# Attention with transposed scores: both heads of a pair in one exponential and one addition

## The chip, the cores and the metric

The kernel runs on one core of a Trainium2 chip. The metric is device time in microseconds (us): the median over runs of one execution each. TensorE (PE in the profile; PEld is its weight load), VectorE (DVE), ScalarE (ACT), GpSimd (POOL) and SyncE (SP, which issues the DMAs) run side by side and wait for each other by semaphores.

## The reference

One layer of an encoder: a linear projection, then side by side an RWKV-7 scan in both directions (half of the width) and grouped-query attention (the other half), an output projection, and a feed-forward block. Two sequences of 512 and 1024 tokens are computed, each with the same 16 meta tokens in front. The change concerns the attention: 8 query heads, 2 key/value heads (query heads 0 to 3 use the first), 64 channels a head, every query of a sequence against all its keys and the 16 meta tokens.

```python
def attend_block(qb, k, v):
    s = jnp.einsum('bqhgd,bkhd->bhgqk', qb, k) * (HEAD_DIM ** -0.5)
    pr = jax.nn.softmax(s, axis=-1)
    return jnp.einsum('bhgqk,bkhd->bqhgd', pr, v)

mix = jnp.concatenate([y_rwkv, y_attn], axis=-1) @ lp['w_out']
```

The result must be close to float32. TensorE multiplies plain float32 (F32), or a cheaper form (F32R, fp32r in rows): where the kernel uses the latter, it splits each operand into a high part of reduced precision and the low rest, and adds three products (high x high, high x low, low x high).

## The kernel before

`build` (L2371) runs the stages one after the other, with a barrier of all engines between them: `project` (layer norm and transposes), `columns` (RWKV projections), `qkv` (attention projections, norm and rotary), `attend`, `scan`, `mixout` (output projection and layer norm) and `ffn`. Each stage writes a program for every engine; the engines' programs are lists in a fixed order, and `wait_ge` holds an engine until a semaphore has reached a count. Between stages the data lie in DRAM (`scratch_...`). There are 12 real tiles of 128 tokens (0 to 3 the short sequence, 4 to 11 the long one) and one tile with the meta tokens.

`qkv`: for each tile 48 split matmuls, then on VectorE the norm and the rotary embedding. The product with the cosine is written by L744 and L745 (heads 0 to 3 and 4 to 7) and L746 (keys), interleaving query heads of the two groups; GpSimd makes the sine part (`qk_turned`, L677) at the same time, and L749, L750 add it.

`attend` (L783 on): keys are transposed once (L994). Then, for each tile of 128 queries: the queries are transposed (L1009), the meta scores of all heads computed (L1016), and for each of the 8 heads in turn
- L1025: scores of 128 queries against 512 or 1024 keys, plain F32, 64 rows of weights, into one of two pairs of PSUM banks (`at_S`)
- L952, L955: VectorE takes the maximum over the keys and joins it with that of the meta scores
- L904: ScalarE takes the exponential with the negated maximum as bias, and sums it
- L1035: TensorE transposes the probabilities in 128x128 blocks into `at_PT`; L985 (VectorE) and L908 (ScalarE) copy them back
- L1050: values, for each key tile the 128 queries as two halves of 64 weight columns, the values as 64 moving columns.

TensorE's order runs one head ahead: scores of head h+1, values of head h-1, transposes of head h. At the tile's end the meta probabilities are transposed (L1073) and their values added (L1075), VectorE inverts the sums (L971) and scales (L977), and SP stores the tile to `scratch_mix`.

`mixout`: for each tile GpSimd and VectorE combine the scan's results (L1967 to L1983) into the left half of `mo_mix`; SP loads the right half from `scratch_mix` (L1860). TensorE transposes all eight blocks (L2047), ScalarE makes the high part (L1945), VectorE the low part (L1988), TensorE multiplies (L2059, 48 split matmuls), and residual and layer norm follow (L1998 to L2017, on GpSimd L1924). In the engines' orders the turn stands two tiles ahead of the product.

## Time and profile before

| | us |
|---|---|
| three runs | 3246.21, 3257.13, 3258.13 |
| median | 3257.13 |
| the profiled execution | 3271.64 |
| its span, first to last instruction | 3269.9 |
| mean granted clock of TensorE in it | 0.905 of full speed |

The page gives each engine's busy time and its share of the span, the span in 40 slices with the clock that was granted to TensorE, and the costliest groups of instructions by line. One matmul of plain F32 is recorded as two instructions, one of F32R as one. A recorded length of a matmul includes the time that its result needs to come out, so that neighbours overlap in the records; the distance of two starts is its price in a row of many. A busy TensorE may be one at half clock.

### The profile page before, as it was taken

The page shows a single profiled execution, that of the slowest core. Times are in us where ns is not written, and L with a number is a line of the kernel's source. Part 1 is how long each engine was busy: PE and PEld are TensorE (multiplying, and loading weights), DVE is VectorE, ACT ScalarE, POOL GpSimd, SP SyncE. Part 2 cuts the span into 40 slices and gives each one's busy share as a digit, 9 for nine tenths or more (in the row PEclk, how much of TensorE's full clock was granted, in tenths as well). Part 3 has the DMA queues.
Part 4 walks back from the last instruction along what each step waited for, and adds up shares of the span by engine and source line. Part 5 has one row for each costly group of instructions (what it writes and reads, how often), then busy time and mean ns, then how long its engine had stood idle before and what let it go on. Part 6 is the DMA issues. An engine that isn't in the chain of part 4 may idle for free. (4 is left out here: it accounts for less than half of the span.)

```text
span 3269.9 us, 61289 instructions
## 1 busy us (share of the span) xinstructions
PE 2796.8 (86%) x25620; PEld 2385.6 (73%) x25620; DVE 1426.5 (44%) x2337; ACT 794.1 (24%) x1439; POOL 763.8 (23%) x448
## 2 busy tenths in 40 slices
PE   2699887999999688888888298799999939999996
PEld 1588775555565588888887176699999939999995
DVE  5245355334444466665563366323223252232334
ACT  2112110223333233333332111221211122111121
POOL 3215033000000211111111355222222132232222
PEclk9999988558889789999998599799999969999998
DMA  4223121000000211111110443522122042222210
GB/s 148 67 66 95 55 80 66 14 14 14 13 6 8 73 43 52 53 51 52 52 42 19 143 139 104 157 61 73 51 64 71 7 149 71 64 64 64 64 38 39
DMA packets 206890, 204.66 MB, mean 63 GB/s; under 512 B 17286, under 2 KB 168966, under 8 KB 206698
## 3 DMA queue, kind: packets, MB, share of 16 engines
q1 hardware_dynamic: 206698, 201.82, 20.2%
q8 instruction: 154, 2.52, 0.3%
q14 instruction: 38, 0.31, 0.0%
HBM read 154.60 MB, written 47.18 MB: 62 GB/s over the span
## 5 line engine op out<-in xcount | busy, mean ns | idle before, releaser
L2184 POOL TENSOR_TENSOR ff_w_lo<-ff_w,ff_w_hi 128x1024 fp32r<-128x1024 f32 x132 | 313.7, 2400 | 755.2 <-ACT ff_w_hi L2211 565.4
L2344 PE MATMUL ff_gu<-ff_x_hi,ff_w_hi 128*128 128x384 f32 x1408 | 472.2, 335 | 2.8 <-DVE ff_x_lo L2264 2.8
L2344 PE MATMUL ff_gu<-ff_x_lo,ff_w_hi 128*128 128x384 f32 x1408 | 471.7, 335 | 0.0
L2344 PE MATMUL ff_gu<-ff_x_hi,ff_w_lo 128*128 128x384 f32 x1408 | 471.7, 335 | 0.0
L2275 DVE SCALAR_TENSOR_TENSOR ff_th<-ff_th,ff_gu 128x384 f32<-128x384 f32 x88 | 48.8, 555 | 581.2 <-ACT ff_th L2224 581.2
L2344 PEld LDWEIGHTS ff_gu<-ff_x_hi,ff_w_hi 128*128 128x128 f32 x1408 | 265.4, 188 | 4.4 <-DVE ff_x_lo L2264 3.6
L2344 PEld LDWEIGHTS ff_gu<-ff_x_hi,ff_w_lo 128*128 128x128 f32 x1408 | 265.4, 188 | 0.8
L2344 PEld LDWEIGHTS ff_gu<-ff_x_lo,ff_w_hi 128*128 128x128 f32 x1408 | 265.3, 188 | 0.0
L2289 DVE TENSOR_TENSOR ff_y<-ff_dn,ff_y 128x512 f32<-128x512 f32 x264 | 180.3, 690 | 136.5 <-PE ff_dn L2357 136.3
L1025 PE MATMUL at_S<-at_kT,at_qT 64*128 64x512 f32 x320 | 210.4, 778 | 0.8 <-DVE at_qT L933 0.8
L2357 PE MATMUL ff_dn<-ff_w_hi,ff_a_lo 128*128 128x512 f32 x528 | 205.8, 390 | 0.0
L2357 PE MATMUL ff_dn<-ff_w_lo,ff_a_hi 128*128 128x512 f32 x528 | 205.8, 390 | 0.0
L2357 PE MATMUL ff_dn<-ff_w_hi,ff_a_hi 128*128 128x512 f32 x528 | 205.4, 389 | 0.0
L1640 PE MATMUL sc_lb<-sc_X,sc_G 64*64 64x64 f32 x4000 | 161.6, 240 | 28.0 <-DVE sc_X L1543 27.7
L1050 PEld LDWEIGHTS at_O<-at_kv,at_probsT 128*64 128x64 f32 x2560 | 103.0, 165 | 103.4 <-issue 69.3
L1640 PEld LDWEIGHTS sc_lb<-sc_X,sc_G 64*64 64x64 f32 x4000 | 147.6, 153 | 38.5 <-DVE sc_X L1543 32.5
L2224 ACT ACTIVATE ff_th<-ff_gu 128x384 f32<-128x384 f32 x88 | 43.3, 492 | 505.0 <-PE ff_gu L2344 505.0
L952 DVE TENSOR_REDUCE at_top<-at_S 128x1 f32<-128x1024 f32 (+1 forms) x96 | 100.3, 1045 | 120.5 <-PE at_S L1025 118.9
L547 PE MATMUL co_mm<-h_hi,co_w_hi 128*128 128x512 f32 x312 | 133.9, 429 | 13.2 <-POOL co_w_lo L402 13.2
L1649 PE MATMUL sc_lb<-sc_XT,sc_Y 64*64 64x64 f32 x4000 | 141.9, 223 | 3.2 <-DVE sc_Y L1533 2.5
L1649 PEld LDWEIGHTS sc_lb<-sc_XT,sc_Y 64*64 64x64 f32 x4000 | 128.6, 138 | 14.6 <-DVE sc_Y L1533 5.4
L547 PE MATMUL co_mm<-h_lo,co_w_hi 128*128 128x512 f32 x312 | 132.9, 426 | 0.0
(244 smaller groups left out, 5102.4 us busy)
## 6 DMA issues: line engine op xcount, KB each, us to landing
ff_w<-in_w_ffn_in SPq DMA_DIRECT2D x88, 512.0 KB, 5.0
ff_w<-in_w_ffn_out SPq DMA_DIRECT2D x44, 512.0 KB, 3.8
sc_x<-scratch_chT SPq DMA_DIRECT2D x72, 256.0 KB, 3.3
pj_x<-in_x SPq DMA_DIRECT2D x13, 512.0 KB, 3.6
co_w<-in_w_in SPq DMA_DIRECT2D x13, 512.0 KB, 5.8
scratch_chT<-co_sh SPq DMA_DIRECT2D x8, 785.0 KB, 4.3
scratch_scan<-sc_out SPq DMA_DIRECT2D x24, 260.0 KB, 2.5
mo_sc<-scratch_scan SPq DMA_DIRECT2D x24, 260.0 KB, 2.9
```

Of the source, the lines that this page charges most:

```text
L547: last = nc.tensor.matmul(mm[:, g, :], w[:, m % 2, k, :], x[:, k, g * 512:(g + 1) * 512], start=(j == 0), stop=(j == len(parts) - 1))
L952: v = step.inc(nc.vector.tensor_reduce(top[:, h % 2:h % 2 + 1], S[:, h % 2].rearrange("p b c -> p (b c)")[:, 0:n * P], AX.X, ALU.max))
L1025: last = nc.tensor.matmul(S[:, h % 2, b, :], qT[rows(h), q, h % 4, :], kT[rows(h), c:c + 512], start=True, stop=True)
L1050: last = nc.tensor.matmul(O[c * 64:c * 64 + 64, h * HEAD:(h + 1) * HEAD], probsT[:, h % 2, at:at + P // 2], kv[:, first + k, P + g * HEAD: ...
L1640: last = nc.tensor.matmul(lb[half(c), s, half(h)], G[half(c), un.ring, c, h, half(c)], X[half(c), s, half(h)], start=True, stop=True)
L1649: last = nc.tensor.matmul(lb[half(c), s, half(h)], Y[half(c), s, l - 1, half(h)], XT[half(c), un.ring, half(h)], start=True, stop=True)
L2184: nc.gpsimd.tensor_tensor(w_lo[:, q, x, :], w[:, q, x, :], w_hi[:, q, x, :].bitcast(F32), ALU.subtract).then_inc(done, 1)
L2224: nc.scalar.activation(th[:, :], gu[:, g, 0, 0:GRP], ACT.Tanh, scale=0.5).then_inc(th_done, 1)
L2275: v = step.inc(nc.vector.scalar_tensor_tensor(out=th[:, :], in0=th[:, :], scalar=1.0, in1=gu[:, g, 0, 0:GRP], op0=ALU.add, op1=ALU.mult))
L2289: nc.vector.tensor_tensor(y[:, t, c], dn[:, n % 4, :], y[:, t, c], ALU.add).then_inc(y_added, 1)
L2344: last = nc.tensor.matmul(gu[:, g, m, 0:GRP], ww[:, q, m, k * P:(k + 1) * P], xx[:, k, g * GRP:(g + 1) * GRP], start=(j == 0), stop=(j == ...
L2357: last = nc.tensor.matmul(dn[:, n % 4, :], aa[:, q, t * P:(t + 1) * P], ww[:, q, 2, c], start=(j == 0), stop=(j == len(parts) - 1))
```

## The change

The attention is rewritten so that scores come out transposed, keys in partitions and queries in columns: the exponential can then be used as moving operand of the value product without a transposition.

- The work is cut in 12 units, each two heads (a pair) by 512 queries. Units 0 to 3 are the short sequence's four pairs, 4 to 11 the long one's two query groups.
- Queries and keys are split in high and low parts and stacked: `K1` holds the keys' high part twice, `Q1` the queries' high and low part, `K2`, `Q2` the keys' low and the queries' high part. So two F32R matmuls give a full score. `Q2` has two rows more, which hold the negated maximum of each query (high and low part) against rows of ones in `K2`: the maximum is subtracted by the matmul itself.
- The maxima come from a second, untransposed computation of the scores, in chunks of 264 (short) or 348 (long) columns for 128 queries and a head (`score`, `most_of`), one unit ahead, spread over the steps of the unit before it. VectorE reduces each chunk, and `negate`, `row` and `rows` bring the maxima into `Q2`.
- A step of the main loop: transposed scores of both heads for one tile of 128 keys (step 0: the 16 meta keys) into the two banks of `at_ST`, one exponential over both banks, one addition of both heads' probabilities to `acc` on GpSimd (not for the meta tokens, whose probabilities start the sum), and values for both heads, plain F32, into the two halves of `at_O`'s partitions.
- At a unit's end `total` sums `acc` over the partitions by a matmul with ones, VectorE inverts the sums (`invert`, two halves) and multiplies (`finish`). The result is transposed and goes to `scratch_oT`.
- `qkv` writes the query heads in their natural order, with one product and one addition for all ten heads.
- `mixout` loads its attention half transposed (`aT`), so that only four blocks a tile are transposed; the high and low parts of the other four are made from SBUF.

```diff
@@ qkv @@
-                    nc.vector.tensor_tensor(y[:, 0], x[:, 0], c.broadcast_to([P, 4, HEAD]), ALU.mult)
-                    nc.vector.tensor_tensor(y[:, 1], x[:, 1], c.broadcast_to([P, 4, HEAD]), ALU.mult)
-                    v = step.inc(nc.vector.tensor_tensor(heads(out[:, q, 512:NQK]), heads(normed[:, q, 512:NQK]), c.broadcast_to([P, 2, HEAD]), ALU.mult))
+                    v = step.inc(nc.vector.tensor_tensor(heads(out[:, q, 0:NQK]), heads(normed[:, q, :]), c.broadcast_to([P, 10, HEAD]), ALU.mult))
...
@@ attend, GpSimd @@
+                for u in range(ATT_UNITS):
+                    wait(pool, total_done, u - 1)
+                    for i in range(1, steps(u)):
+                        pool.wait_ge(exp_done, step0(u) + i + 1)
...
+                        nc.gpsimd.tensor_tensor(acc[:, u % 2, :, :], prob[:, :, at % ROOM, :],
+                                                prob_meta[:, u % 2, :, :] if i == 1 else acc[:, u % 2, :, :], ALU.add).then_inc(acc_done, 1)
@@ attend, ScalarE @@
+                def exp(u, i):
+                    act.wait_ge(st_done, item(u, i, 1) + 1)
...
+                        nc.scalar.activation(prob[:, :, n % ROOM, :], ST[:, :, :], ACT.Exp, scale=SCALE).then_inc(exp_done, 1)
@@ attend, VectorE @@
+                def most_of(s, c):
...
+                    nc.vector.tensor_reduce(top[:, s % 2, c // len(starts), c % len(starts):c % len(starts) + 1], S[:, n % 2, 0:unit_keys(s)[2]],
+                                            AX.X, ALU.max).then_inc(s_read, 1)
+                def invert(u, x):
+                    dve.wait_ge(total_done, u + 1)
...
+                    nc.vector.reciprocal(inv[:, cols], R[:, cols]).then_inc(inv_done, 1)
...
+                    for i in walk(s):
+                        if s >= 2 and i == (2 if main else 0):
+                            invert(s - 2, 0)
+                        for part in range(3):
+                            for c in share(s, i, part):
+                                most_of(s, c)
+                            if s >= 2 and i == (2 if main else 0) and part == 0:
+                                invert(s - 2, 1)
+                            if s >= 2 and i == (2 if main else 0) and part == 1:
+                                finish(s - 2)
+                        if s < 8 and i == (1 if main else 0):
+                            split(4 + s)
+                        if s < ATT_UNITS and i == (tiles(u) - 1 if main else 0):
+                            negate(s)
@@ attend, TensorE @@
+                def score(s, c):
...
+                    wait(pe, s_read, n - 1)
+                    cols = slice(th // 2 * P, (th // 2 + 1) * P)
+                    nc.tensor.matmul(S[:, n % 2, 0:width], Q1[:, group, head, cols], K1[:, g, at:at + width], start=True, stop=False)
+                    nc.tensor.matmul(S[:, n % 2, 0:width], Q2[0:HEAD, group, head, cols], K2[0:HEAD, g, at:at + width], start=False, stop=True).then_inc(s_done, 1)
+                def score_t(u, i, h):
...
+                    wait(pe, exp_done, step0(u) + i)
+                    nc.tensor.matmul(ST[0:m, h, :], K1[:, g, keys], Q1[:, group, head, :], start=True, stop=False)
+                    nc.tensor.matmul(ST[0:m, h, :], K2[0:HEAD + 2, g, keys], Q2[0:HEAD + 2, group, head, :], start=False, stop=True).then_inc(st_done, 1)
+                def value(u, i):
...
+                    for h in range(2):
...
+                        last = nc.tensor.matmul(O[h * HEAD:(h + 1) * HEAD, u % 2, :], v, p, start=(i == 0), stop=(i == n))
...
+                    for i in walk(s):
+                        final = i == walk(s)[-1]
+                        if main:
+                            score_t(u, i, 0)
+                        for c in share(s, i, 0):
+                            score(s, c)
+                        if main:
+                            score_t(u, i, 1)
+                        for c in share(s, i, 1):
+                            score(s, c)
+                        if main and final and s < ATT_UNITS:
+                            row(s, 0)
+                        if main and i > 0:
+                            value(u, i - 1)
+                        for c in share(s, i, 2):
+                            score(s, c)
+                        if s >= 2 and i == (1 if main else 0):
+                            total(s - 2)
+                        if s < 8 and main and i in (2, 3):
+                            turn(4 + s, i - 2)
+                        if main and final and s < ATT_UNITS:
+                            row(s, 1)
+                    if main:
+                        value(u, tiles(u))
@@ mixout @@
-                    sp.dma_start(mix[:, q, RW:D], d["mix"][rows, RW:D]).then_inc(in_loaded[q], 16)
+                    sp.dma_start(aT[:, q, :, :], d["oT"].rearrange("(k p) t -> p k t", p=P)[:, :, rows]).then_inc(in_loaded[q], 16)
...
+                    dve.wait_ge(hi_done, 2 * t + 1)
+                    wait(dve, product_done, t - 1)
+                    nc.vector.tensor_tensor(m_lo[:, q, 4:8, :], aT[:, q, :, :], m_hi[:, q, 4:8, :].bitcast(F32), ALU.subtract).then_inc(lo_done, 1)
```

## Rows read from the trace of the kernel before

**Rows 1.** The page: busy shares, and the granted clock in 40 slices.
```profile
PE 2796.8 (86%) x25620; PEld 2385.6 (73%) x25620; DVE 1426.5 (44%) x2337; ACT 794.1 (24%) x1439; POOL 763.8 (23%) x448
PEclk9999988558889789999998599799999969999998
```

**Rows 2.** Windows of the attention: length, busy us (instructions) by engine, clock, DMA share, GB/s.
```profile
556.00:562.00 6.00, 3.67 (x17) 3.06 (x17) 3.24 (x7) 0.00 (x0) 0.00 (x0) 0.72 0.17 62
562.00:718.00 156.00, 145.12 (x789) 80.16 (x789) 58.26 (x140) 36.81 (x102) 0.00 (x0) 0.59 0.05 16
718.00:1064.00 346.00, 318.65 (x2907) 200.54 (x2908) 153.89 (x255) 110.42 (x198) 0.00 (x0) 0.86 0.03 10
1064.00:1069.00 5.00, 0.69 (x2) 0.00 (x0) 0.69 (x1) 0.00 (x0) 0.26 (x1) 0.90 0.14 54
```

**Rows 3.** Groups by line and shape, 535 to 1072: busy us, mean ns; idle before.
```profile
L1025 PE MATMUL at_S<-at_kT,at_qT 64*128 64x512 f32 x320 | 210.4, 778 | 0.8 <-DVE at_qT L933 0.8
L1050 PE MATMUL at_O<-at_kv,at_probsT 128*64 128x64 f32 x2560 | 117.5, 255 | 17.2 <-ACT at_probsT L908 17.0
L1035 PE MATMUL at_PT<-at_ident,at_probs 128*128 128x128 f32 x640 | 115.4, 332 | 16.3 <-ACT at_probs L904 16.3
L952 DVE TENSOR_REDUCE at_top<-at_S 128x1 f32<-128x1024 f32 x64 | 78.2, 1222 | 86.1 <-PE at_S L1025 84.8
L904 ACT ACTIVATE at_probs<-at_S,at_neg_top 128x1024 f32<-128x1024 f32 x64 | 71.0, 1110 | 67.1 <-DVE at_neg_top L955 67.1
L908 ACT ACTIVATE at_probsT<-at_PT 128x512 f32<-128x512 f32 x64 | 38.2, 597 | 175.5 <-PE at_PT L1035 175.5
L952 DVE TENSOR_REDUCE at_top<-at_S 128x1 f32<-128x512 f32 x32 | 22.1, 690 | 34.4 <-PE at_S L1025 34.1
L971 DVE RECIPROCAL at_inv<-at_m_sum 128x8 f32<-128x8 f32 x12 | 2.4, 203 | 0.4
```

**Rows 4.** Timeline of TensorE in a long tile: start, length, what.
```profile
762.86 1.09 PE L1035 MATMUL at_PT<-at_ident,at_probs 128*128 128x128 f32 x8 [1.71 <-ACT at_probs L904]
...
775.12 1.98 PE L1025 MATMUL at_S<-at_kT,at_qT 64*128 64x512 f32 x4
777.03 1.15 PE L1050 MATMUL at_O<-at_kv,at_probsT 128*64 128x64 f32 x32
778.11 1.09 PE L1035 MATMUL at_PT<-at_ident,at_probs 128*128 128x128 f32 x8
779.13 1.98 PE L1025 MATMUL at_S<-at_kT,at_qT 64*128 64x512 f32 x4
```

**Rows 5.** Timeline of TensorE in a short tile at half clock.
```profile
645.38 2.07 PE L1025 MATMUL at_S<-at_kT,at_qT 64*128 64x512 f32 x2
647.39 1.12 PE L1050 MATMUL at_O<-at_kv,at_probsT 128*64 128x64 f32 x16
648.44 1.12 PE L1035 MATMUL at_PT<-at_ident,at_probs 128*128 128x128 f32 x4
649.48 2.07 PE L1025 MATMUL at_S<-at_kT,at_qT 64*128 64x512 f32 x2
```

**Rows 6.** Windows, line L2357 alone (512 columns), then L2344 alone (384).
```profile
2240.00:2330.00 90.00, 33.05 (x144) 27.00 (x144) 1.00 0.21 58
...
2240.00:2330.00 90.00, 57.60 (x332) 57.33 (x331) 1.00 0.21 58
```

**Rows 7.** Groups of VectorE, then of GpSimd, whole span.
```profile
L745 DVE TENSOR_TENSOR qk_out<-qk_normed,qk_cos 128x256 f32<-128x256 f32 x13 | 14.3, 1097 | 0.0
L744 DVE TENSOR_TENSOR qk_out<-qk_normed,qk_cos 128x256 f32<-128x256 f32 x13 | 5.5, 426 | 1.6
...
L1924 POOL TENSOR_TENSOR mo_x<-mo_x,mo_bias 128x1024 f32<-128x1024 f32 x12 | 28.7, 2392 | 11.2 <-DVE mo_x L2017 11.2
```

**Rows 8.** Timeline of TensorE in mixout: transposes of two tiles that follow each other.
```profile
1935.95 1.09 PE L2047 MATMUL mo_tp<-mo_ident,mo_mix 128*128 128x128 f32 x8
...
1951.27 1.09 PE L2047 MATMUL mo_tp<-mo_ident,mo_mix 128*128 128x128 f32 x8
```

## What the change should do to the time

> **What bounds the kernel now.** I read the page's busy shares and the clock row first [rows 1]: TensorE is busy 86% of the span, twice as much as any other engine, and its granted clock is 1.00 through most of the feed-forward half but falls to about half in slices 8 to 10, where the attention stands. Then the stretches of the attention [rows 2]. Keys and values have landed at 556; the four 128-query tiles of the short sequence take 562 to 718, 39 us each, at a mean clock of 0.59; the eight tiles of the long one take 718 to 1064, 43 us each, at 0.86. TensorE is busy 93% and 92% of these, so it sets the pace. From 556 to 1069, where the next stage begins, are 513 us. This is the part that the change rewrites.
>
> The groups of instructions say what TensorE does there [rows 3]: scores 210 us, values 118 us, and transposes of probabilities 115 us. The timeline of a long tile at full clock [rows 4] shows the period of one head: 4 score instructions (two plain f32 matmuls of 512 columns, each recorded as two) from 775.12 to 777.03, 32 value instructions to 778.11, eight transposes to 779.13: 4.01 us. In a short tile at half clock the period is 4.10 us for half the keys, and TensorE has no gap in it [rows 5]: it is slow by its clock, not by waiting.
>
> **Prices of TensorE.** Two rows of the feed-forward stage, at clock 1.00 and without gap, give the split (f32r) form [rows 6]: 33.05 / 144 = 0.230 us for 512 columns, 57.60 / 332 = 0.174 us for 384. A line through both gives 0.158 us for 348 and 0.121 for 264. Plain f32 costs 1.91 / 4 = 0.478 us for each recorded instruction of 512 columns, 0.96 a matmul; 128 columns cost 1.02 / 8 = 0.128 [rows 4].
>
> The new value product is a plain f32 matmul of 512 columns for each head, 64 columns of weights wide, one into partitions 0 to 63 and one into 64 to 127. The old one has such halves too, and there 32 instructions of 64 columns took 1.08 us, 0.034 each [rows 4], less than the 0.478 x 64/512 = 0.060 that the long ones would give: neighbouring halves overlap. In the old order (first half twice, other half twice) the steady pace is two instructions at a time. A lone pair in that order can overlap only its middle two, so I take three slots, 3 x 0.478 = 1.43 us a pair; the ends are two slots, 0.96, and four, 1.91.
>
> **The attention, part by part.** There are 12 units (a pair of heads by 512 queries): 4 short ones with 4 key tiles and the meta tokens (5 steps), 8 long ones with 8 key tiles (9 steps). At full clock a long unit costs TensorE:
> - transposed scores, 4 split matmuls a step: 36 x 0.230 = 8.3 us
> - untransposed scores for the row maxima: 24 chunks of two: 48 x 0.158 = 7.6
> - values, one pair a step: 9 x 1.43 = 12.9; column sums, one pair: 1.4
> - the maxima as rows: 16 instructions of 128 columns, 2.05; eight query transposes 1.0
>
> That is 33.3 us. A short one costs 20 x 0.230 + 32 x 0.121 + 6 x 1.43 + 3.05 = 20.1. Twelve units: 8 x 33.3 + 4 x 20.1 = 347; less 4 for unit 0's chunks, which run before the loop, and 4 for four units without query transposes: 339 us. The 640 probability transposes are gone.
>
> Clock: half of this time is the split form, which held 1.00 (the 2.4 GHz level) [rows 6]; the other half, values, sums and row products, is plain f32. The old tiles lost their clock after a boundary at which TensorE stood idle 1.71 us [rows 4]; the new loop should have no stall above 1.3 us. I take 0.95, between 0.86 [rows 2] and 1.00: 339 / 0.95 = 357 us.
> What the skill adds: the Trainium skill, TensorE: Matmul & The Clock Gate, section Part 4: PE-mode transpose, says that transposes do not count as a busy TensorE. The stretch of half clock without a gap agrees as far as it goes, a quarter of it being transposes [rows 5]; by this rule the clock would rise towards 1.00 and the 18 us for it fall away.
>
> Handoffs. One exponential covers both heads, 128x1024: 1.11 us [rows 3], about 1.3 with both handoffs. TensorE's next transposed score waits for it, because the two banks of at_ST are one pair with no second buffer. Between stand two chunks and a value pair, 2 x 0.32 + 1.43 = 2.1 us: covered by 0.8. If values overlapped fully (0.96) it would be covered still, by 0.3. After the meta step no value pair is there: stall 0.7 us a unit. The addition of both heads on GpSimd, 128x1024, costs 2.39 us [rows 7] in a step of 3.3: covered.
>
> VectorE: a maximum over n columns costs 158 + 1.04 n ns (690 for 512, 1222 for 1024) [rows 3], so 0.52 for 348, three a step: covered. But its queue also holds, at steps 1 and 2, a query split (two operands in SBUF) and two reciprocals of 256 columns, and the chunks queue behind these; TensorE may be two chunks ahead, then waits. The split can be held up by GpSimd's addition: L745 took 1097 ns where its twin L744 took 426 [rows 7]. The only reciprocal in the trace is 203 ns for 8 columns [rows 3]: less the fixed 158, 5.6 ns a column, so 256 cost 1.6 us; the low end is a plain pass, 0.42. Two reciprocals, the final product 0.7, three maxima 1.6 make 5.5 us in a step of 3.3: about 1.4 us of stall after the buffers are used, and as much again after the split. I take 0.7 + 2.8 = 3.5 us a unit, 42 in all; ends 0.7 (covered) and 8 (nothing covered).
> The Trainium skill, VectorE: DVE Perf Modes, section First, the fixed hardware budget, says that the reciprocal is an iterative divide with a repeat count of 8. As an estimate from it that is 256 x 8 / 0.96 GHz = 2.1 us each; it would add 1 us a unit, 12 us in all. No row has one so long.
>
> Before the loop: k_hi is four copies of 832 columns on ScalarE, 3.5 us by its rate (1.11 for 1024, 0.60 for 512), k_lo 1.9; six rounds of eight transposes at half clock, 6 x 2.1 + 0.5 = 13; eight query halves, each with two 512-column copies, 8 x 1.2 and two splits, 11.2; 16 chunks of 264 for unit 0 at VectorE's 0.5, 8; fifth query tile, maxima and rows 6.7. Together 44 us, where the old stage has 6 (556 to 562) [rows 2]. Full clock and overlap could bring it to 30. Tail: last addition 2.4, sums 1.4, reciprocals 3.2, product and store 2: 9 us, 5 before.
>
> Sum: 44 + 357 + 42 + 9 = 452 against 513: 61 us less.
>
> **The other edits.** In qkv three products and two additions become one of each. TensorE has no gap there, so only the last tile's tail counts: nothing, at most 1 us either way, as the one product stands beside the same GpSimd work as L744 to L746. In mixout four of eight transposes a tile go (0.5 us), but one low part is now computed from two SBUF operands right when GpSimd runs its 2.39 us addition [rows 7]. Tiles are 15.3 us apart there [rows 8], above TensorE's 48 x 0.230 + 2: the chain over VectorE and GpSimd decides. It may grow by up to 1.4 us a tile where it decides. Between -6 and +17 us; I take +8 (six tiles). The transposed load in pieces of 512 bytes is prefetched two tiles ahead: nothing, 3 us at the stage's start if not. The result's store on SP's queue stands behind query loads that wait for splits already done: nothing.
>
> **How the numbers follow.** The profiled execution took 3271.6 us, its span is 3269.9. -61 + 8 = -53 gives 3218.6 for that execution; it lies 14.5 above the median of the three runs, 3257.1, and by the same -53 I predict 3204 us. Cases:
> - Forecast, 0.52: 3165 to 3240.
> - Rival A, everything overlaps, 0.15: values 0.96 a pair (104 pairs, -49) and 0.7 to 1 us of stalls (-30): about 3125. For it: old values overlap in pairs. Against: the long pair's order.
> - Rival B, VectorE's queue or the clock eats it, 0.17: stalls of 8 us a unit (+54) give 3258; values not overlapping (+50) 3254; clock 0.86 as in the old long tiles (339/0.86 = 394, +37) 3241. For it: the reciprocal has hardly a row. GpSimd's addition stretched to 3.3 us by held-up ports belongs here.
> - Rival C, slower, 0.16: the plain f32 half of the new TensorE time holds the clock down, as it stayed at half without a gap in the short tiles. At 0.59: 339 / 0.59 = 575, +218, stalls hidden, -42: 3380. It decides from a mean clock of 0.80 down (339/0.80 = 424, +67, which gives 3271). Against it: the tiles got their clock back in the same mix, and now half is split form.
>
> About 0.5% (3241 to 3273) is what a measurement of this kernel can tell from no change. Faster: 0.52 + 0.15 + 0.02 of B = 0.69. Same: 0.15. Slower: 0.16. The range leaves out C and the far end of A: 3120 to 3275.
>
> **What would show it.** Probability transposes gone; split matmuls of 512 columns 0.23 us apart; a value pair in 1.4 us; a long step about 3.3 us and a long unit about 38; the clock of the loop above 0.9; TensorE's waits in the loop mostly for VectorE's maxima at steps 1 and 2, none long for the exponential; 44 us from the landing of keys to the first exponential; mixout up to 1.4 us a tile slower. I am wrong if the mean clock is below 0.85, if reciprocals take over 2 us each, or if TensorE waits in every step.

## The result, and the profile after

| | before | after |
|---|---|---|
| median of four runs, us | 3257.63 | 3348.31 |
| lowest and highest | 3246.21 to 3276.62 | 3341.20 to 3373.74 |
| the profiled execution | 3271.64 | 3349.7 |
| its span | 3269.9 | 3347.9 |

The ratio is 1.0286, with a 95% interval from 1.0214 to 1.0359: the change makes the kernel slower by about 2.9%. The forecast was 3204 us with a range from 3120 to 3275; it was wrong in its sign.

Where the 78.0 us between the two spans lie shows when each stage begins, read from the first load that it issues on SP's queue. This table also holds the experiments of the next section; "clock" is the mean granted clock in the attention's main loop (603 to 1050 of before, 603 to 1066 of after, the same part in the others). The stages are those of one profiled execution each.

Each ratio below is against runs of before on the same chip (medians of 3249.37 to 3258.53 us). One of the four executions of x1_own_sem, 3336.81 us, was a slow one at a lower granted clock; the others took 3278.68, 3289.82 and 3319.14 us, so that its median says little and its stages are what is read below.

| kernel | median us | profiled span | attention | its clock | scan | mixout | ffn |
|---|---|---|---|---|---|---|---|
| before | 3257.63 | 3269.9 | 520.2 | 0.78 | 735.9 | 243.6 | 1221.7 |
| after | 3348.31 | 3347.9 | 536.5 | 0.80 | 737.2 | 304.8 | 1221.6 |
| x1_own_sem | 3304.48 | 3276.7 | 519.6 | 0.84 | 738.4 | 250.0 | 1221.7 |
| x2_before_late | 3310.10 | 3299.6 | 501.1 | 0.83 | 737.7 | 291.8 | 1221.4 |
| x3_one_score | 3202.06 | 3200.6 | 389.6 | 0.95 | 736.5 | 301.6 | 1223.5 |
| x4_both | 3148.47 | 3145.4 | 390.8 | 0.95 | 736.1 | 250.0 | 1222.0 |
| x5_full_rows | 3220.28 | 3214.5 | 408.0 | 0.98 | 733.9 | 300.1 | 1223.0 |
| x6_values_r | 3302.05 | 3306.1 | 496.9 | 0.80 | 735.4 | 303.5 | 1223.2 |
| x7_both_swap | 3141.83 | 3143.8 | 391.3 | 0.96 | 736.6 | 244.7 | 1223.2 |
| x8_rows66 | 3218.47 | 3215.3 | 405.5 | 0.99 | 736.4 | 301.5 | 1224.0 |
| x9_both64 | 3407.32 | 3405.2 | 594.2 | 0.64 | 736.6 | 300.9 | 1222.5 |
| x10_before_full | 3167.08 | 3167.6 | 416.0 | 1.00 | 736.7 | 243.3 | 1222.1 |

Of the 78.0 us the attention has 16.3, mixout 61.2 and the scan 1.3; all before the attention is 0.8 shorter. So there are two questions: why mixout, where I had put 8 us, lost 61, and why the attention, where I had 61 us of gain, lost 16. Against the forecast of -53 us that makes 131 us: 53 in mixout, 77 in the attention.

One caution on the attention: its code in x2_before_late is that of before, and it took 501.1 and 520.2 us, at clocks of 0.83 and 0.78; in x1_own_sem and after it is the same as well, with 519.6 and 536.5. Between two executions of one attention some 19 us can lie, and they go with the clock. The profiled execution of before was a long one for its kernel (3271.64 us, median 3257.63), so the 16 us are nearer the low end of what the attention lost: between the medians lie 90.7 us, not 78.0.

The page of after, busy shares and granted clock in 40 slices (compare [rows 1]):

```profile
PE 2843.5 (85%) x23495; PEld 2341.4 (70%) x23495; DVE 1400.5 (42%) x2247; ACT 793.5 (24%) x1327; POOL 958.7 (29%) x529
...
PEclk9999897769769799999997778799999969999998
```

The windows of after: length, busy us (instructions) of TensorE, its weight loads, VectorE, ScalarE, GpSimd, then clock, DMA share, GB/s. They are the part before the loop, the loop, its tail, a stretch inside the loop, and mixout (compare [rows 2]):

```profile
556.00:603.00 47.00, 34.41 (x138) 23.08 (x139) 18.61 (x35) 19.83 (x38) 0.00 (x0) 0.65 0.10 29
603.00:1066.00 463.00, 458.86 (x1471) 209.31 (x1470) 176.00 (x313) 123.12 (x147) 179.15 (x77) 0.80 0.03 10
1066.00:1084.00 18.00, 8.19 (x31) 2.48 (x29) 4.06 (x3) 3.07 (x3) 9.43 (x4) 0.82 0.04 15
876.00:914.00 38.00, 37.58 (x100) 16.46 (x100) 9.18 (x19) 7.33 (x8) 14.09 (x6) 0.64 0.00 1
1821.00:2126.00 305.00, 181.18 (x648) 130.99 (x648) 148.32 (x212) 42.65 (x56) 121.09 (x85) 0.76 0.32 104
```

TensorE is busy in 458.86 of 463.00 us of the loop: no wait for another engine ends last there, and it still took 70 us more than forecast (469 from 603 to 1072, where the sum had 357 + 42 = 399). The fourth row matters as much: 37.58 of 38.00 us busy, and a clock of 0.64. No idleness that the records show goes with that clock. The last row is a stage in which TensorE is busy 59%.

Groups of the attention in after, 535 to 1084: busy us, mean ns, then idle before and its releaser (compare [rows 3] and, for GpSimd, [rows 7]):

```profile
L905 POOL TENSOR_TENSOR at_acc<-at_prob,at_acc 128x1024 f32<-128x1024 f32 x68 | 160.4, 2359 | 196.8 <-ACT at_prob L952 195.9
L1135 PE MATMUL at_O<-at_prob,at_kv 128*64 128x512 f32 x320 | 103.6, 731 | 0.1
L1098 PE MATMUL at_S<-at_K,at_Q 64*128 64x348 f32 x192 | 92.5, 482 | 0.0
L952 ACT ACTIVATE at_prob<-at_ST 128x1024 f32<-128x1024 f32 x80 | 81.9, 1024 | 249.2 <-PE at_ST L1122 249.2
L1097 PE MATMUL at_S<-at_K,at_Q 128*128 128x348 f32 x192 | 79.1, 412 | 0.0
...
L1098 PEld LDWEIGHTS at_S<-at_K,at_Q 64*128 64x128 f32 x256 | 55.6, 217 | 71.8 <-issue 70.2
L1029 DVE RECIPROCAL at_inv<-at_R 128x256 f32<-128x256 f32 x24 | 41.7, 1745 | 34.1 <-PE at_R L1144 34.1
```

The untransposed scores, the two matmuls at L1097 and L1098, are the row to look at: by their mean they are as dear as the value product. And the weight loads of L1098, those with 64 rows, have 71.8 us of idle time before them, nearly all of it "issue": they wait for no engine, and yet they do not run beside the matmul before them. In the timeline below, the load of the L1098 at 829.61 also begins at 829.61, while that of L1097, at 829.12, runs beside L1122.

The timeline of TensorE in long units of after (start, length, what): a value pair and what follows it, and a transposed score with a chunk, both at full clock, then the same scores at half clock. `64*128` means 64 rows of weights, 128 columns of them:

```profile
819.87 1.08 PE L1135 MATMUL at_O<-at_prob,at_kv 128*64 128x512 f32 x4
820.88 0.41 PE L1121 MATMUL at_ST<-at_Q,at_K 128*16 128x512 f32 x1
...
828.79 0.50 PE L1121 MATMUL at_ST<-at_Q,at_K 128*128 128x512 f32 x1
829.12 0.39 PE L1122 MATMUL at_ST<-at_Q,at_K 66*128 66x512 f32 x1
829.35 0.32 PE L1097 MATMUL at_S<-at_K,at_Q 128*128 128x348 f32 x1
829.61 0.42 PE L1098 MATMUL at_S<-at_K,at_Q 64*128 64x348 f32 x1
829.96 0.50 PE L1121 MATMUL at_ST<-at_Q,at_K 128*128 128x512 f32 x1
...
876.12 0.80 PE L1121 MATMUL at_ST<-at_Q,at_K 128*128 128x512 f32 x1
876.72 0.63 PE L1122 MATMUL at_ST<-at_Q,at_K 66*128 66x512 f32 x1
877.14 0.49 PE L1097 MATMUL at_S<-at_K,at_Q 128*128 128x348 f32 x1
877.57 0.66 PE L1098 MATMUL at_S<-at_K,at_Q 64*128 64x348 f32 x1
878.15 0.79 PE L1121 MATMUL at_ST<-at_Q,at_K 128*128 128x512 f32 x1
```

The distance of two starts is the price. At full clock one transposed score and one chunk take 829.96 - 828.79 = 1.17 us, where the sum had 0.46 + 0.316 = 0.78. The parts: the matmul in front of the 64-row one holds the engine 0.26 us (0.158 by the sum), the 64-row one 0.35, and the first 128-row one after it 0.33 (0.230). Its neighbour with 66 rows, L1122, costs 0.23 as expected. The value pair, 1.01 us from 819.87 to 820.88, is cheaper than my 1.43.

Mixout, first in before: SP's loads for a tile, the low parts whose end is the later event, and VectorE opening that tile (for the transposes that release the loads, see [rows 8]):

```profile
1937.32 0.96 SPq L1856 DMA_DIRECT2D mo_sc<-scratch_scan  x2
1949.50 1.28 DVE L1988 TENSOR_TENSOR mo_m_lo<-mo_tp,mo_m_hi 128x512 fp32r<-128x512 f32 x2
1950.69 0.96 DVE L1967 TENSOR_TENSOR mo_o<-mo_sc 128x520 f32<-128x520 f32 x1
```

The loads leave 13.4 us before VectorE opens the tile, and it does not wait. Then the timeline of after over two tiles: VectorE's low parts, SP's loads for the next tile, and what waits for them.

```profile
1943.90 2.40 POOL L2024 TENSOR_TENSOR mo_x<-mo_x,mo_bias 128x1024 f32<-128x1024 f32 x1
1944.59 2.27 DVE L2088 TENSOR_TENSOR mo_m_lo<-mo_aT,mo_m_hi 128x512 fp32r<-128x512 f32 x1
1946.78 0.68 DVE L2090 TENSOR_TENSOR mo_m_lo<-mo_tp,mo_m_hi 128x512 fp32r<-128x512 f32 x1
1947.70 0.86 SPq L1956 DMA_DIRECT2D mo_sc<-scratch_scan  x2
...
1950.08 0.41 SPq L1959 DMA_DIRECT2D mo_aT<-scratch_oT  x1
...
1955.46 0.70 DVE L2067 TENSOR_TENSOR mo_o<-mo_sc 128x520 f32<-128x520 f32 x1 [8.01 <-DMA mo_aT<-scratch_oT]
...
1979.46 0.70 DVE L2067 TENSOR_TENSOR mo_o<-mo_sc 128x520 f32<-128x520 f32 x1 [7.43 <-DMA mo_aT<-scratch_oT]
```

Nothing is prefetched any more. SP issues a tile's loads 0.24 us after VectorE's last low part has ended (1947.46), and VectorE, which opens the next tile, stands 8.01 us for them. The period of a tile is 1979.46 - 1955.46 = 24.0 us, where it was 15.3 [rows 8]. The waits in a stretch of the stage, 1880 to 2080 (us in total, times, longest):

```profile
DVE mo_o L2067 <- DMA mo_aT<-scratch_oT: 57.0, 9, 8.0
PE mo_G L2142 <- DMA mo_aT<-scratch_oT: 50.9, 7, 8.4
```

### The profile page after: what moved, and what is told of

It reads as the page before. It is cut to its first block and busy times, and to the rows that moved or that the text cites. A ratio compares the mean times of both kernels' runs of the same rounds, so it can differ in the third digit from the quotient of the medians.

```text
span 3347.9 us, 56274 instructions
## 1 busy us (share of the span) xinstructions
PE 2843.5 (85%) x23495; PEld 2341.4 (70%) x23495; DVE 1400.5 (42%) x2247; ACT 793.5 (24%) x1327; POOL 958.7 (29%) x529
## 5 line engine op out<-in xcount | busy, mean ns | idle before, releaser
L1008 DVE TENSOR_REDUCE at_top<-at_S 128x1 f32<-128x348 f32 (+1 forms) x256 | 126.4, 494 | 281.9 <-PE at_S L1098 281.7
L905 POOL TENSOR_TENSOR at_acc<-at_prob,at_acc 128x1024 f32<-128x1024 f32 x68 | 160.4, 2359 | 196.8 <-ACT at_prob L952 195.9
L952 ACT ACTIVATE at_prob<-at_ST 128x1024 f32<-128x1024 f32 x80 | 81.9, 1024 | 249.2 <-PE at_ST L1122 249.2
L1472 POOL TENSOR_TENSOR sc_H<-sc_H,sc_WC 128x512 f32<-128x512 f32 x44 | 56.5, 1284 | 288.2 <-DVE sc_H L1652 288.2
```

The costliest lines, as they stand in the source:

```text
L905: nc.gpsimd.tensor_tensor(acc[:, u % 2, :, :], prob[:, :, at % ROOM, :], prob_meta[:, u % 2, :, :] if i == 1 else acc[:, u % 2, :, :], ALU ...
L952: nc.scalar.activation(prob[:, :, n % ROOM, :], ST[:, :, :], ACT.Exp, scale=SCALE).then_inc(exp_done, 1)
L1008: nc.vector.tensor_reduce(top[:, s % 2, c // len(starts), c % len(starts):c % len(starts) + 1], S[:, n % 2, 0:unit_keys(s)[2]], AX.X, ALU. ...
L1472: nc.gpsimd.tensor_tensor(H[:, s], H[:, s], w, ALU.mult).then_inc(h_ok[s], 1)
```

## The experiments

**Mixout: which wait?** In both kernels one wait stands ahead of all loads of a tile. With the transposed load it was changed from the transposes' counter (`tp_done`, 2(t - 1) in before, where a tile counts twice; t - 1 is the same event in after, where it counts once) to that of VectorE's low parts (`lo_done`, 2(t - 1)). x1_own_sem gives the transposed load that wait, a place later in SP's order and a semaphore of its own, and the row loads their old wait; ScalarE, the first reader of the transposed half, waits for the new semaphore.

```diff
-                    hold(sp, lo_done, 2 * (t - 1), sp_passed)
+                    hold(sp, tp_done, t - 1, sp_passed)
@@ after the row loads of a tile, behind the store of the one before @@
+                def load_aT(t, q):
+                    hold(sp, lo_done, 2 * (t - 1), sp_passed)
+                    sp.dma_start(aT[...], d["oT"]...).then_inc(aT_loaded[q], 16)
```

> The changed kernel, but in mixout the transposed attention half is loaded by a DMA of its own that signals its own semaphore; the other four loads of a tile are released again by the transposes (tp_done), as before. Theory (the loads are released too late): mixout's 305 us fall back to about 250, and the whole from 3348 by 50 to 60 to about 3293, still above the kernel before by the attention's 16 us and a few us for the low part made from SBUF. Rival (VectorE held up by GpSimd's ports, 2.27 us instead of 0.68 for that low part): mixout stays above 290, the whole above 3335.

Measured: ratio to before 1.0185 (1.0104 to 1.0265); mixout 250.0 us instead of 304.8. So 55 of the 61 us go with the wait and the place of the transposed load. VectorE, GpSimd and TensorE no longer wait for that load either, so this run alone doesn't say what the wait is worth. What is left is 6.4 us over before.

x2_before_late is the other half of the proof: the kernel before, without any of the change, with the later wait alone.

```diff
-                    hold(sp, tp_done, 2 * (t - 1), sp_passed)
+                    hold(sp, lo_done, 2 * (t - 1), sp_passed)
```

> The kernel before with one word changed: in mixout the loads of a tile wait for the low parts (lo_done) instead of the transposes (tp_done) two tiles back. Theory (late release): slower by 45 to 60 us, about 3310, all in mixout, with VectorE waiting 7 to 8 us a tile for the DMA. Rival (ports): no change, 3257, since no operation of VectorE or GpSimd is changed.

Measured: ratio 1.0183 (1.0127 to 1.0240), mixout 291.8 us, 48 more than before. In the stretch from 1850 to 2100 VectorE waits 57.9 us for the loads in nine tiles, at most 8.2. One word in one line costs nearly as much in the old kernel as in the new: 48 us are the wait's, and some 7 of the 55 are left for the transposed load's own time.

**Attention: the second score matmul.** x3_one_score leaves out the second matmul of each chunk. The maxima then come from the high part of the keys alone. As they are only subtracted ahead of the exponential and divided out again, the result doesn't need them exact.

```diff
-    nc.tensor.matmul(S[...], Q1[...], K1[...], start=True, stop=False)
-    nc.tensor.matmul(S[...], Q2[0:HEAD, ...], K2[0:HEAD, ...], start=False, stop=True).then_inc(s_done, 1)
+    nc.tensor.matmul(S[...], Q1[...], K1[...], start=True, stop=True).then_inc(s_done, 1)
```

> The changed kernel without the second matmul of each untransposed score chunk (L1098, 64 rows of weights): the maxima are then those of scores without the keys' low part, close to the true ones, and any value close to the maximum gives the same softmax. 256 matmuls go. If a chunk's price is that of its columns (0.158 each at full clock), they were worth 256 x 0.16 = 40 us, at the mean clock of 0.80 about 50. Theory (the 64-row form is dearer, 0.35 and more from its start to the next at full clock, and its dearer neighbour too): 0.61 to 0.71 a chunk falls to about 0.25, 256 x 0.4 = 100 us at full clock, 110 to 130 in all, whole about 3230. If TensorE's clock falls further by it, less.

Measured: ratio 0.9831 (0.9784 to 0.9879). The attention fell from 536.5 to 389.6 us, by 147 us, and its clock rose from 0.80 to 0.95. The 256 matmuls left out were worth 192 x 0.158 + 64 x 0.121 = 38 us by my prices, and the 110 to 130 us expected from the dearer form alone were too few as well: they left out what the clock gives back. x4_both puts this and x1_own_sem together.

> Both edits, of x1 and of x3. If the two causes lie in different stages they add: 3348 - 55 - 115 = about 3178, faster than the kernel before by 2.4%. If mixout's loss came from the attention (the state of the DMA queues, the clock), they do not add.

Measured: 3148.47 us, ratio 0.9674 (0.9628 to 0.9719), attention 390.8, mixout 250.0: the two effects add. It is 30 us below the 3178 expected, by what the score matmul was worth more.

**Its rows or its number?** x5_full_rows keeps two matmuls in a chunk, but gives the second one 128 rows.

```diff
-    nc.tensor.matmul(S[...], Q2[0:HEAD, ...], K2[0:HEAD, ...], start=False, stop=True).then_inc(s_done, 1)
+    nc.tensor.matmul(S[...], Q1[...], K1[...], start=True, stop=True).then_inc(s_done, 1)
```

> Edit: in the score chunk the second matmul is given the 128-row operands of the first again instead of its own 64 rows, so that both matmuls of a chunk have 128 rows; the second overwrites the first, and the scores so lack the low key part. Question: why did a chunk of scores cost 0.60 to 0.71 us in the changed kernel, where the prediction had 0.316 us for its two matmuls? Theory (the 64-row form): TensorE can't load a weight of 128 rows beside a matmul of 64 rows or the other way round, and the loads stand between the matmuls. Then the chunk falls to 0.32 to 0.38 us at full clock, the attention from 536.5 us to between 430 and 470 us, and the whole to about 3250 to 3290 us. Rival (the count: every pair of matmuls that reads one score buffer costs this much, whatever its rows): the chunk stays at 0.60 us or more and the attention within 15 us of 519 to 536 us, the whole at 3320 to 3350 us. On the clock: if it is the idle time between matmuls that lowers it, the mean granted clock of the attention rises from 0.80 towards 0.95; if it is the unrounded float32 of the value matmuls, it stays near 0.80.

Its timeline of TensorE, then its loop by the window:

```profile
829.96 0.33 PE L1097 MATMUL at_S<-at_K,at_Q 128*128 128x348 f32 x1
830.13 0.32 PE L1098 MATMUL at_S<-at_K,at_Q 128*128 128x348 f32 x1
830.29 0.39 PE L1121 MATMUL at_ST<-at_Q,at_K 128*128 128x512 f32 x1
830.51 0.39 PE L1122 MATMUL at_ST<-at_Q,at_K 66*128 66x512 f32 x1
830.74 0.33 PE L1097 MATMUL at_S<-at_K,at_Q 128*128 128x348 f32 x1
```
```profile
604.00:940.00 336.00, 312.68 (x1450) 171.09 (x1448) 176.98 (x307) 120.52 (x145) 181.83 (x77) 0.98 0.04 13
```

Measured: the chunk 830.29 - 829.96 = 0.33 us, chunk and transposed score 0.78 against 1.17 in after; attention 408.0 us; clock 0.98; the whole 3220.28, 0.9888 (0.9857 to 0.9919) of before. The same number of matmuls, with twice the rows in half of them, is 128 us faster. It beat even the theory's lower end for the attention (430), which had not counted the clock in full. The rival, that the count decides, has fallen.

x8_rows66 gives the second matmul 66 rows, two more than in after.

```diff
-    ... Q2[0:HEAD, ...], K2[0:HEAD, ...], start=False, stop=True).then_inc(s_done, 1)
+    ... Q1[0:HEAD + 2, ...], K1[0:HEAD + 2, ...], start=True, stop=True).then_inc(s_done, 1)
```

> Edit: the second matmul of a score chunk reads rows 0 to 65 of the first one's operands, and overwrites it; the maxima so lack the low parts of query and key. It has two rows more than in the changed kernel. Question: is it the number of rows, or a form of up to 64 rows, that costs? The matmul of 66 rows in the transposed scores started 0.23 us after its neighbour with its weight load hidden, so the theory (a form of up to 64 rows stands apart, one of 66 is like one of 128) expects what 128 rows gave: a chunk of 0.33 us, the attention 403 to 415 us, its clock 0.95 or more, the whole 3210 to 3230 us. Rival (any change in the number of rows uncovers the load): chunk 0.55 to 0.65, the attention 500 to 540 us, the clock near 0.80.

Measured: attention 405.5 us, clock 0.99, the whole 3218.47, ratio 0.9885 (0.9862 to 0.9907): like 128 rows. Two rows more make the attention 131 us shorter. So 66 is on the side of 128, and 64 is not. Both edits also read other operands and overwrite the first product instead of adding to it (the maxima so lack the low parts); the next run and x10_before_full change nothing but rows.

**Does the 64-row matmul pay, or the change of form?** x9_both64 makes the first matmul of a chunk a 64-row one too.

```diff
-    nc.tensor.matmul(S[...], Q1[:, group, head, cols], K1[:, g, at:at + width], start=True, stop=False)
+    nc.tensor.matmul(S[...], Q1[0:HEAD, group, head, cols], K1[0:HEAD, g, at:at + width], start=True, stop=False)
```

> Edit: in the changed kernel the first matmul of a score chunk reads 64 rows as well, so that a chunk has two matmuls of 64 rows; the scores under the maxima lack the product of the low query part. The number of changes between the 64-row form and the 128-row form stays two for each chunk that stands between transposed scores, and falls where chunks follow each other. Question: does every 64-row matmul pay, or every change of form? Theory (the change pays): the second 64-row matmul starts 0.16 to 0.18 us after the first with its load hidden, the step keeps its length and the attention 515 to 540 us. Rival (each 64-row matmul pays for its own load): the step grows by some 0.2 us for each of about 230 chunks, the attention is 560 us or more. The clock, if the 64-row form itself holds it down: below 0.78. If it is only the gaps at the changes: 0.78 to 0.86.

The timeline of TensorE at full clock, and the window of its loop:

```profile
857.61 0.50 PE L1121 MATMUL at_ST<-at_Q,at_K 128*128 128x512 f32 x1
857.94 0.40 PE L1122 MATMUL at_ST<-at_Q,at_K 66*128 66x512 f32 x1
858.27 0.42 PE L1097 MATMUL at_S<-at_K,at_Q 64*128 64x348 f32 x1
858.53 0.31 PE L1098 MATMUL at_S<-at_K,at_Q 64*128 64x348 f32 x1
858.78 0.50 PE L1121 MATMUL at_ST<-at_Q,at_K 128*128 128x512 f32 x1
```
```profile
606.00:1127.00 521.00, 515.20 (x1445) 221.51 (x1444) 172.22 (x307) 120.05 (x143) 178.29 (x77) 0.64 0.03 8
```

Measured: the way from one transposed score to the next is 858.78 - 857.61 = 1.17 us, the same as in after, though twice as many matmuls have 64 rows. What costs is the change of form: 0.33 instead of 0.23 on the last 128-row matmul (its 66-row half here), about 0.26 and 0.25 in the chunk, 0.33 behind it. That is the theory in its sum, at full clock; in one detail it was off, for the second 64-row matmul starts 0.26 us after the first and not 0.16 to 0.18, as every change costs about 0.10 us on the matmul before it and 0.10 on the one behind. But the attention took 594.2 us (the whole 3407.32, ratio 1.0442, from 1.0400 to 1.0483), far above the theory's 540 and inside what the rival expected, by another way: the clock fell to 0.64. The text on record had that apart ("below 0.78" if the 64-row form itself holds it down), and this is the arm that came true. With no more changes of form than in after (6 in a long step, where after has 7) and TensorE busy 99% in both, more of the 64-row form gave less clock. So the short pauses at the changes, which the records count as busy, don't explain it either.

**What else could hold the clock?** The prediction's rival C said plain float32. x6_values_r leaves the score chunks as in after and makes the value product F32R, both heads into one bank.

```diff
-    last = nc.tensor.matmul(O[h * HEAD:(h + 1) * HEAD, u % 2, :], v, p, start=(i == 0), stop=(i == n))
+    last = nc.tensor.matmul(O[:, u % 2, :], v, p, start=(i == 0 and h == 0), stop=(i == n and h == 1))
@@ prob, prob_meta and a copy of the values, which v now reads, are F32R @@
```

> Edit: the probabilities and values go through TensorE rounded (float32r) in matmuls 128 wide, both heads added into one bank; it leaves out keeping the two heads apart and the full precision of the values. The score chunks stay those of the changed kernel. Question: what holds the clock down in the attention. If the unrounded value matmuls do (the prediction's rival C): the mean granted clock of the attention rises from 0.80 to 0.93 or more. If the score chunks with their gaps do: it stays within 0.78 to 0.86. By its rows a pair of value matmuls falls from 1.01 us to 2 x 0.230 = 0.46 us at full clock; some 250 value pairs with one step each then give 0.55 us x 250 = some 140 us at full clock if TensorE alone sets the pace; less where VectorE's turn of the scores (some 2.6 us a step) becomes the bound. Expected attention 420 to 460 us with a clock of 0.95, 460 to 500 us with one of 0.80.

```profile
602.00:1026.00 424.00, 413.39 (x1306) 224.80 (x1304) 180.53 (x313) 124.16 (x149) 179.96 (x77) 0.80 0.03 10
```

Measured: the work on TensorE is less (attention 496.9 us against 536.5), the clock stays at 0.80, and the whole took 3302.05 us, 1.0127 (1.0096 to 1.0159) of before. The plain float32 of the values isn't what holds it down.

x10_before_full asks the same of the kernel before, whose score matmuls all have 64 rows [rows 3].

```diff
-    ... qT[rows(h), q, h % 4, :], kT[rows(h), c:c + 512], start=True, stop=True)
+    ... qT[:, q, h % 4, :], kT[:, c:c + 512], start=True, stop=True)
```

> Edit, to the kernel before: its score matmuls (plain float32, 512 columns) read all 128 rows of the turned queries and keys, where it reads the 64 of one head; it so adds the scores of two heads that should stay apart. Question: is the low clock of the old attention (0.59 in the short tiles, 0.86 in the long ones) also the 64-row form's doing? Theory: yes. The mean granted clock of the loop goes from 0.78 to 0.93 or more and the attention from 520 us to 400 to 450 us, the whole to 3140 to 3190 us. Rival (it is the transposes, or the plain float32): clock 0.75 to 0.85, the attention 490 to 525 us, the whole 3225 to 3265 us.

Its loop by the window, and a head's period on TensorE's timeline:

```profile
604.00:947.00 343.00, 304.00 (x3238) 197.38 (x3238) 182.91 (x330) 127.02 (x249) 0.00 (x0) 1.00 0.04 15
```
```profile
789.23 1.88 PE L1025 MATMUL at_S<-at_kT,at_qT 128*128 128x512 f32 x4
791.04 1.15 PE L1050 MATMUL at_O<-at_kv,at_probsT 128*64 128x64 f32 x32
792.13 1.09 PE L1035 MATMUL at_PT<-at_ident,at_probs 128*128 128x128 f32 x8
793.06 1.88 PE L1025 MATMUL at_S<-at_kT,at_qT 128*128 128x512 f32 x4
```

Measured: clock 1.00 over the whole loop, attention 416.0 us instead of 520.2, the whole 3167.08, ratio 0.9720 (0.9698 to 0.9743). At full clock a head takes 3.83 us where it took 4.01 [rows 4], which is 0.18 x 64 heads and half of it x 32 short ones, some 14 of the 104 us; the rest is the clock. The same number of instructions, the same transposes, the same plain float32, and 39 us in which TensorE stands: only the rows of the scores differ. The edit leaves out keeping two heads apart: the scores of two are added. A kernel that fills the other 64 rows with zeros instead was not run. This also turns the comparison of the two attentions round: freed of the 64-row form they take 416.0 (x10_before_full) and 405.5 to 408.0 us (x8_rows66, x5_full_rows). The rewriting was worth about 8 to 10 us there, and 26 with one score matmul (x3_one_score, 389.6).

**The last 6 us of mixout.** x7_both_swap adds to x4_both that VectorE takes the transposed half after its own half.

```diff
+                    dve.wait_ge(hi_done, 2 * t + 2)
+                    wait(dve, product_done, t - 1)
+                    nc.vector.tensor_tensor(m_lo[:, q, 0:4, :], tp[...], m_hi[:, q, 0:4, :]..., ALU.subtract)
                     nc.vector.tensor_tensor(m_lo[:, q, 4:8, :], aT[...], m_hi[:, q, 4:8, :]..., ALU.subtract)
```

> Edit: to the kernel with one score matmul and the row loads on their old wait (x4_both) is added that VectorE, in its turn of the mixing stage, subtracts the half of the rows that it made itself before the half that came by transposed load. Question: where the last 6 us of the mixing stage come from (250.0 us against 243.6 before). Theory (port): VectorE's subtraction over the transposed load runs beside GpSimd's work on the same tile and takes 2.27 us where its like took 0.68 us; moved behind the other half it starts after that work is over and falls to at most 1.6 us; the mixing stage goes to 242 to 246 us and the whole to 3140 to 3146 us. Rival (the order is nothing to it, the tile's period is set by another engine): the mixing stage stays at 249 to 251 us and the whole at 3147 to 3150 us.

VectorE's two low parts in x4_both, then in x7_both_swap:

```profile
1801.93 2.26 DVE L2096 TENSOR_TENSOR mo_m_lo<-mo_aT,mo_m_hi 128x512 fp32r<-128x512 f32 x1
1804.12 0.68 DVE L2098 TENSOR_TENSOR mo_m_lo<-mo_tp,mo_m_hi 128x512 fp32r<-128x512 f32 x1
```
```profile
1802.72 0.68 DVE L2096 TENSOR_TENSOR mo_m_lo<-mo_tp,mo_m_hi 128x512 fp32r<-128x512 f32 x1
1803.32 1.66 DVE L2098 TENSOR_TENSOR mo_m_lo<-mo_aT,mo_m_hi 128x512 fp32r<-128x512 f32 x1
```

Measured: the part with two operands in SBUF went from 2.26 to 1.66 us (1.59 in the next tile), mixout from 250.0 to 244.7 us, 1.1 above before. Over the 12 tiles the operation's busy time fell from 20.6 to 17.7 us, which is 2.9 of the 5.3; where the rest comes from was not tried. The whole took 3141.83 us, 0.9644 (0.9617 to 0.9670) of before. Its interval overlaps that of x4_both, so the gain rests on the stage's time, not on the whole. It is the fastest version: it computes all that the reference asks and is 3.6% faster than before and 6.2% faster than after.

## Why the prediction was wrong, step by step

**"The transposed load ... is prefetched two tiles ahead: nothing."** This step failed: 48 us by the wait alone (x2_before_late), 55 with the load's place (x1_own_sem). I priced the new transfer and did not follow the wait in front of it, which stands ahead of all loads of the tile, not only of the new one. The change of that wait was in the whole diff, though not in the excerpt shown ahead of the prediction. The question to ask was when the event that releases the loads comes in a tile's period, before and after: the low part is VectorE's last work of the turn, and what it does next is the work that these loads feed.

**Untransposed scores, "48 x 0.158 = 7.6".** The price of 0.158 us came from rows with 128-row weights only [rows 6]. The matmul it was used for has 64 rows, in between others of 128, and there chunk and transposed score together take 1.17 us instead of 0.78 (x5_full_rows has the 0.78). That is 0.39 a chunk. No row of before had a split matmul with 64 rows; the unknown price should have had a range, and its chunks are the most frequent work of a step. It was the dearest step of the prediction: x3_one_score gives 147 us for matmuls priced at 38. x10_before_full now shows that the old scores paid as well, 4.01 - 3.83 = 0.18 us a head.

The prediction did not weigh what a page has on this. The Trainium skill, TensorEngine Tiling (Array Packing), section Tiling Modes, lists tilings with 64 rows as configurations of their own and says that changing the mode "drains the TensorE". The timelines of after and x9_both64 agree, with 0.39 us a chunk for the two changes, and so does x8_rows66, in which 66 rows cost nothing.

**Values, "three slots, 1.43".** Measured 1.01, near the low end of 0.96: the neighbouring halves overlap in this order too. This gave 104 x 0.42 = 44 us back. The sum also lacks that a value product, 64 columns of weights wide, is itself a change of form. In x5_full_rows, where no 64-row matmul hides it, the 128-row matmul before a value pair costs 831.16 - 830.91 = 0.25 us and the first behind it 832.43 - 832.16 = 0.27, each about 0.10 above 0.16.

**Stalls, "3.5 us a unit, 42 in all".** Measured 463.00 - 458.86 = 4 us of idle TensorE in the loop. The reciprocal was sized rightly: 1745 ns against my 1.6 us. The estimate of 2.1 us from the Trainium skill, VectorE: DVE Perf Modes, section First, the fixed hardware budget, is not borne out: the row has 1745 ns. The stalls were hidden because TensorE was slower. With the scores cheap they return: in x5_full_rows TensorE stands 23 of 336 us, 11.1 of them for VectorE's maxima, 8.1 for the negated maxima and 3.7 for the exponential of the meta step.

**The clock, "I take 0.95".** Measured 0.80. Rival C had the right number for where it decides (0.80) and the wrong cause. Plain float32 is not it (x6_values_r), nor idle time, since the clock was 0.64 in a stretch with TensorE busy 99%. In both attentions it follows the rows of the score matmuls (x8_rows66, x9_both64, x10_before_full); why rows should lower it, no run shows. The rule of the Trainium skill, TensorE: Matmul & The Clock Gate, section Part 4: PE-mode transpose, that transposes don't count as a busy TensorE, doesn't explain the half clock of [rows 5]: x10_before_full has all 640 probability transposes, and its loop ran at 1.00, while after has none of them and ran at 0.80.

Put together: 339 us at full clock, less 44 for the values, plus 240 chunks in the loop x 0.39 = 94, is 389; divided by 0.80 this is 486, and 469 was measured. It is too high by 17 because half clock doesn't double a step. A long step takes 4.05 us at full clock (828.79 to 832.84, and the prices above give 4.05), and 7.13 us at 0.50 (868.99 to 876.12): 1.76 times as long. A mean of 0.80 is two fifths of the time at half clock, and 469 x (0.6 + 0.4 / 1.76) = 388, an estimate from these rows, meets the 389.

With 128 rows the same sum is (339 - 44) / 0.99 = 298 us, and with the 23 us of waits that come back 321; in x8_rows66 the loop takes 338 us up to the end of its last values (604 to 942). The change of form around the value pairs, 104 x 0.20 = 21 us, is as large as this gap of 17; in after it stands inside the 0.39 of the chunks beside them.

**What held.** 44 us before the loop: 47. The exponential of both heads, 1.11: 1.02, and TensorE's weight loads waited 5.9 us for it in the whole attention. GpSimd's addition, 2.39: 2.36, covered. The tail, 9: 12. The other edits of qkv, nothing: 0.8 us less up to the attention's start, which lies between 546.5 and 551.0 us in all runs. Mixout's "up to 1.4 us a tile" from a low part with two operands in SBUF beside GpSimd's addition: 2.17 to 2.27 us against 0.68 in eight of the 12 tiles, in which GpSimd's addition had begun before it, and 0.68 in the four in which it had not. That is 12.5 us, of which 6.4 show in the stage; my 8 was near for this term. With the order changed, 5.3 us of the stage are gone.

Two small slips of reading and adding stand in the prediction and carry nothing: half clock is in slices 8 and 9 of [rows 1], the tenth has 0.8; and four copies of 832 columns come to 3.7 us by its rate, not 3.5.

The condition under which I said I would be wrong, a mean clock below 0.85, is what happened. My chance for slower, 0.16, hung on one mechanism in the attention. I had given none to a wait moved in a stage whose transfers I thought hidden.

## What to carry to other kernels

When a diff moves a wait in front of transfers, look up on the timeline when the new releaser comes in the period and what its engine does next; a load that waits for the engine that will need it is not a prefetch, however many buffers it has. Price a matmul from rows with the same number of weight rows and columns and the same neighbours. Where long matmuls of 64 rows stand among others of 128, try them with 66 or more, or leave them out: here that was worth 128 to 147 us of 3348. In the kernel before, 128 rows gave 104 us in the attention and 91 us between the medians without any rewriting, in a run that adds two heads' scores; that a correct form would keep this was not tried.

## What the runs showed of the hardware

- Between 64 and 66 rows of weights lies a border: a 66-row matmul of 512 columns costs 0.23 us beside 128-row ones with its load hidden, a 64-row one costs two changes of form, about 0.39 us together, on itself and its neighbours (after, x8_rows66). A pair with 64 columns of weights costs its 128-column neighbours about 0.10 us on each side (x5_full_rows).
- A granted clock of 0.50 is the level of 1.2 GHz, 1.00 that of 2.4 GHz; what lies between is a mean over both. In this attention it went with the rows and not with how busy TensorE was. With TensorE busy 99% it was 0.64 with two 64-row matmuls a chunk, 0.80 with one; with none it was 0.98 and 0.99 at 93% busy, and 1.00 at 89% busy in the old attention, which had 0.78 at 93% with 64 rows.
- This is no rule for every mix. The scan, most of whose matmuls have 64 rows as well, ran at a mean clock of 0.92 with TensorE busy 615 of 700 us. Its matmuls are 64 columns long, those of the attention 264 to 512. Whether that is the difference was not tried, and stays open.
- A VectorE subtraction with both operands in SBUF took 2.17 to 2.27 us when it began 0.7 to 0.8 us into GpSimd's 2.40 us addition (after), 1.59 to 1.66 when it began 1.3 to 1.4 us into it (x7_both_swap), and 0.68 outside it. The part that reads PSUM took 0.68 inside it. Where the subtraction began first (after, 2094.84), it took 0.68 and the addition 2.80.
